# Head stage of a fused mLSTM layer: products with v moved next to the scores, transposes and mask reordered

**Profile.** The page is one execution under the profiler, slowest core; times in us unless marked ns, Lnnn a source line. Parts: engine busy times, 40 slices in busy tenths (PEclk is TensorE's granted clock), DMA queues, the critical chain, the costliest instruction groups (busy, mean ns, idle before and its releaser), DMA issues.

```text
span 1175.5 us, 17103 instructions
## 1 busy us (share of the span) xinstructions
PE 1157.5 (98%) x5897; PEld 984.6 (84%) x5897; DVE 919.9 (78%) x998; ACT 625.5 (53%) x909; POOL 162.2 (14%) x171
## 2 busy tenths in 40 slices
PE   5999999999999999999999999999999999999998
PEld 5888788878887888888888888888888788888887
DVE  6899986989989989888885547888885446777766
ACT  4444565756554556555544445555554445555542
POOL 0000130102121221222120001121120000221200
PEclk9999999999999999999999999999999999999999
DMA  9999998999999977978866578788775666676552
GB/s 371 397 402 401 398 359 322 369 405 378 361 387 370 399 201 203 262 217 252 244 215 235 194 222 229 211 260 233 211 241 190 225 195 182 192 194 182 193 198 74
DMA packets 260953, 316.66 MB, mean 269 GB/s; under 512 B 6328, under 2 KB 187264, under 8 KB 251944
## 3 DMA queue, kind: packets, MB, share of 16 engines
q1 hardware_dynamic: 259488, 312.50, 79.9%
q0 software_dynamic: 944, 3.34, 0.8%
q10 hardware_dynamic: 474, 0.21, 0.1%
HBM read 313.90 MB, written 2.12 MB: 269 GB/s over the span
## 4 chain that ended last, share of the span: by engine, by line
PE 90%; DMA 5%; DVE 3%; issue 1%; SPq 1%; POOL 1%; ACT 0%; DVEq 0%
PE ps L1489 27%; PE ps L1495 14%; PE ps L1529 9%; PE ps L1531 9%; PE ps L1530 9%; PE ps L1598 6%; PE ps L1599 5%; PE ps L1601 5%; DMA mod_raw<-in_l_w_mod_dram 3%; DMA m<-in_l_w_mod_dram 1%; DVE acc L1129 1%; PE ps L1689 1%; PE ps L1606 1%; DVE w_lo L1110 1%; SPq L412 1%
## 5 line engine op out<-in xcount | busy, mean ns | idle before, releaser
L1110 DVE TENSOR_TENSOR w_lo<-raw,w_hi 128x1024 fp32r<-128x1024 f32 x384 | 472.5, 1233 | 155.5 <-ACT w_hi L675 154.4
L675 ACT ACTIVATE w_hi<-raw 128x1024 fp32r<-128x1024 f32 x384 | 406.1, 1058 | 348.0 <-PE ps L1531 154.3
L1489 PE MATMUL ps<-hm,w_hi 128*128 128x512 f32 x1406 | 338.9, 391 | 0.2 <-DVE hm L1393 0.2
L1489 PEld LDWEIGHTS ps<-hm,w_hi 128*128 128x128 f32 x1406 | 257.4, 188 | 49.0 <-DVE hm L1393 0.4
L1495 PEld LDWEIGHTS ps<-hm,w_lo 128*128 128x128 f32 x1408 | 182.7, 191 | 8.1
L1495 PE MATMUL ps<-hm,w_lo 128*128 128x256 f32 x1408 | 185.3, 283 | 0.0
L1598 PE MATMUL ps<-w_hi,hm 128*128 128x512 f32 x380 | 152.6, 402 | 0.0
L1599 PE MATMUL ps<-w_lo,hm 128*128 128x512 f32 x380 | 149.0, 392 | 0.0
L1601 PE MATMUL ps<-w_hi,hm 128*128 128x512 f32 x352 | 138.1, 392 | 0.0
L1529 PE MATMUL ps<-w_hi,act_hi 128*128 128x512 f32 x344 | 134.1, 390 | 0.0
L1531 PE MATMUL ps<-w_hi,act_lo 128*128 128x512 f32 x344 | 134.0, 390 | 0.0
(11 more groups left out here) (199 smaller groups left out, 1112.7 us busy)
## 6 DMA issues: line engine op xcount, KB each, us to landing
raw<-in_l_w_up_dram SPq DMA_DIRECT2D x88, 1024.0 KB, 5.9
raw<-in_l_w_in_dram SPq DMA_DIRECT2D x96, 512.0 KB, 12.1
mod_raw<-in_l_w_mod_dram SPq DMA_DIRECT2D x48, 1024.0 KB, 8.0
raw<-in_l_w_down_dram SPq DMA_DIRECT2D x44, 1024.0 KB, 5.0
m<-in_l_w_mod_dram SPq DMA_DIRECT2D x32, 640.0 KB, 14.2
raw<-in_l_w_out_dram SPq DMA_DIRECT2D x16, 1024.0 KB, 10.5
m<-in_l_w_mod_dram SPq DMA_DIRECT2D x15, 768.0 KB, 13.2
mod_third<-in_l_w_mod_dram SPq DMA_DIRECT2D x8, 1024.0 KB, 8.0
```

Of the source, the lines that this page charges most:

```text
L675: nc.scalar.activation(w_hi[:, v % 4, :], raw_half(v), ACT.Copy).then_inc(w_hi_made, 1)
L1110: nc.vector.tensor_tensor(w_lo[:, v % 4, :], raw_half(v), w_hi[:, v % 4, :].bitcast(f32), ALU.subtract)\
L1489: return mm(ps[:, 4 + w % 4, :], w_hi[:, v % 4, j * P:(j + 1) * P], both, start=(k == 0), stop=stop, skip_group_check=True)
```

**Timings so far.**

| what | value |
|---|---|
| median of 3 runs | 1176.36 us |
| the profiled execution's own time | 1177.22 us |
| its span in the profile | 1175.5 us |
| PE busy | 1157.5 us (98%) |
| PE weight loads (PEld) busy | 984.6 us |
| DVE busy | 919.9 us (78%) |
| ACT busy | 625.5 us (53%) |
| POOL busy | 162.2 us (14%) |
| mean granted TensorE clock | 0.996 |

**Task.**

```python
D_MODEL, SEQ, ML_HEADS, ML_DQK, ML_DV, D_FF = 2048, 256, 8, 128, 256, 5632

hm = rms_norm(x) * (1.0 + sc1) + sh1
proj = hm @ w_in                       # q, k, v, o, g of 8 heads
# per head, chunk by chunk:
p = jnp.exp(dmat - m_t[..., None]) * jnp.einsum('bhtd,bhsd->bhts', qc, kc)
num = w_inter[..., None] * jnp.einsum('bhtd,bhdv->bhtv', qc, C) + jnp.einsum('bhts,bhsv->bhtv', p, vc)
den = w_inter * jnp.einsum('bhtd,bhd->bht', qc, n) + jnp.sum(p, axis=-1)
h_c = num / jnp.maximum(jnp.abs(den), jnp.exp(-m_t))[..., None]
...
hs = rms_norm(hs) * h_norm
y = (jax.nn.sigmoid(o) * hs) @ w_out
x = x + g1 * y                         # then the MLP, with w_up and w_down
```

**Change tried.** Step offsets of the product with v and of the transposes go up by one half; all steps derived from them (`E_PV + 1`, `+ 2`, `+ 3`, `E_HT + 1`) move with them. The product with v of head h then stands at half 11 + 5h, where the scores of head h + 1 (6 + 5(h + 1)) also stand; in `attend` it is issued ahead of them. On GpSimd the mask of head h + 1 is issued ahead of the power of head h, no longer behind its sigmoid.

```diff
-    E_SCORES, E_PV, E_HT, E_HEAD = 6, 10, 14, 5
+    E_SCORES, E_PV, E_HT, E_HEAD = 6, 11, 15, 5
...
                 nc.gpsimd.tensor_scalar(o_sig[:], o_sig[:], 0.5, 0.5, ALU.mult, ALU.add)\
                          .then_inc(sig_made, 1)
-                if h + 1 < H:
-                    mask(h + 1)
...
             mask(0)
             for h in range(H):
+                if h + 1 < H:
+                    mask(h + 1)
                 head(h)
```

**Effect.** Change in run time: +0.38%.

The change makes the kernel slower: 1180.79 us (median of 7 runs, 1180.46 to 1181.25) against 1176.49 us (7 runs, 1175.59 to 1177.87), a ratio of 1.0038 with a 95% interval of 1.0028 to 1.0047. The profiled execution after took 1180.79 us with a span of 1179.1 us (before 1175.5), at a mean granted clock of 0.996 in both. So the 3.6 us between the spans are not a matter of the clock.

A forecast was written before the change was run, and what follows sets the result against it. TensorE was taken to bound the kernel, busy 40.00 and 39.90 of 40 us in the head stage. A gain of about 1.2 us and an end wait of 1.2 us cancel: 1176.36 becomes 1176.3 us, range 1174.6 to 1178.0.

The forecast's parts named there:

- The step that failed: Head stage: only what gives TensorE a gap, or takes one away, reaches the end; no cost inside the heads counted.
- The mask: Seven heads: VectorE's 7.0 us of waiting for the mask vanish, off the path; TensorE wins only its one 0.5 us wait.
- The merged stretch: Product with v and scores together: one change from float32 to split products less in seven heads, 0.1 us each, 0.7 in all.
- The end of the stage: Last head: VectorE's row-block addition comes ahead of the low parts, ending at 378.1 us; TensorE waits about 1.2 us.
- The other side: Slower case: VectorE further behind at the last head, TensorE stands 3 to 4 us, 1179 us; slower by over 0.2% had 0.14.

The follow-up runs named there:

- the kernel with two moves of row additions: Changed kernel with row additions of halves 13, 18, 23, 28, 33, 38 one half ahead and that of half 50 moved to 51; 1180.17 us, ratio 1.0030.

**Why the prediction was wrong.**

The prediction was 1176.3 us (1174.6 to 1178.0), no change by more than 0.2%, and the kernel became 4.3 us slower.

**The main cause.** The later steps put `h_ms` (the mean and denominator of a head) and GpSimd's small power of it into a half in which VectorE has a row-block addition of 2.34 us and, without a gap, a split of 1.21 us behind it. The power, 0.7 us when VectorE pauses, takes 3.9 us there and ends only when VectorE does. VectorE waits 1.2 to 1.3 us for it, the gated tile comes late in five heads, and TensorE, which has no slack, loses 0.67 us each time: from the scores of head 2 to those of head 7 it took 83.98 us instead of 80.54, +3.4 us. With only these additions (and the transfers tied to them) moved, behind the gated tile, the power took 0.7 us, the scores stood 16.08 us apart instead of 16.80, and the kernel took 1177.5 us. With the additions put behind `h_ms` in the kernel before, the power took 3.5 to 3.9 us in four of six heads, and 0.7 us in the two where VectorE happened to pause in between.

By the Trainium skill, SBUF — State Buffer, section Who interferes with whom, a VectorE instruction with two SBUF inputs contends with a GpSimd instruction that reads SBUF. For VectorE's 2-port modes the same section says that whichever engine issues first has the shared ports for the whole instruction and the other fully blocks. The trace agrees on a block: both VectorE operations have two SBUF inputs, and the power starts 0.16 us behind the first. If only the first had blocked it, it would have taken about 2.9 us (the 2.18 us left of the addition and its own 0.7, an estimate); it took 3.9 us, through both in a row. That the ports are the reason was not isolated; what the runs show is that a power that meets unbroken work of VectorE waits for its end.

**The step that failed.** The prediction said that only what gives TensorE a gap or takes one away counts, and then looked for a new gap only at the end of the stage. It moved the other steps of a head as if each kept its duration, and so put the cost in the heads at nothing: GpSimd's power, and the gated tile behind it, it did not look at. The runs showed a cost of 0.69 us in each of five heads there, 3.4 us in all. The kernel before already had the evidence: six powers at 0.7 to 1.6 us and two, in heads 6 and 7, at 3.86 us, exactly the two with a row addition behind `h_ms`.

**The mask.** The prediction said that VectorE's 7.0 us of waiting for the mask would vanish and bring nothing in itself. Both hold. It counted a gain of 0.5 us for TensorE's one wait for the gated tile. That held too, and the stretch got 0.7 us shorter (17.33 us from the scores of head 1 to head 2, 18.01 before). It came with the mask's new place and not with the offsets: with that place alone and the old offsets the stretch took 17.27 us. The total there was 1176.25 us against 1176.32, so a gain of this size did not show in the median.

**The merged stretch.** It gave 0.1 us a head for having the product with v and the scores together, 0.7 us in all. With the waits taken out, the scores stood 16.08 us apart against 16.11 before: 0.03 us a head, 0.2 us in all. That term was three times too large.

**The end of the stage.** It said that VectorE's addition ahead of the last low parts would make TensorE wait 1.2 us. It waited 1.2 us, with the same instructions of VectorE ahead of the low parts as forecast. With the additions in the heads moved out of the way, as above, and that one moved one half back as well, the time fell from 1177.50 to 1176.16 us.

**The other side.** The slower case was given as 1179 us, by VectorE running behind at the last head. That was 2.6 us slower, against 4.3 measured, and the place was wrong: the delay came in every head from 1 to 5, and the last head waited no longer than the forecast 1.2 us.

With the late gated tiles and the wait at the end both removed, by moving row additions, the kernel took 1176.16 us against 1176.70, ratio 0.9993 (0.9984 to 1.0002). So no gain of the change could be measured: TensorE was already busy 40.00 of 40 us in the stage, and what showed in the time were the waits that the change added.

**What to carry to other kernels.**

Before a step is moved to another slot of a pipelined schedule, look at what the other engines do in the new slot, not only at whether the inputs are there. A small GpSimd operation on a chain with little slack should get a gap of VectorE, or stand ahead of VectorE's long operations; the spread between the shortest and the longest instance of one line (0.7 and 3.86 us) is where a trace tells of it. Where the bound engine has no gaps in a stage, a new order there can hardly win anything.

**What the runs showed of the hardware.**

- A GpSimd operation on 128 x 2 elements took 0.7 us when VectorE paused and 3.9 us when VectorE had an addition (2.34 us) and a split (1.21 us) in a row; it ended 0.6 us behind the split. Started behind a split alone it took 1.6 us and again ended 0.6 us behind it. Between addition and split the trace has no pause (289.08 and 289.00).
- GpSimd's mask of 128 x 256 elements spreads alike, 0.4 us at the least and up to 3.67 us in the changed kernel; there nobody waits for it.
- A stop of TensorE cost more than its recorded idle time: 0.52 us recorded were 0.67 us between starts.
- In the kernel with two moves of row additions TensorE stopped for 4.2 us (5.78 us busy in the 10 us around it). In the 4 us behind the stop the granted clock was 0.50, its lower level of 1.2 GHz, and it was at 1.00 again 6 us behind it; over these 10 us 39 instructions were done, and 47 in the next 10. The wait of 4.2 us made its stretch 6.9 us longer.
